# Single operations moved on VectorE and ScalarE, and the stored expert results added by GpSimd

**Profile.** How to read it: one execution, slowest core, us unless ns; L and a number is a source line. 1 busy time by engine, 2 the same in 40 slices (tenths; PEclk the granted TensorE clock), 3 DMA queues, 4 the chain that set the end, 5 groups by cost and what they waited for, 6 DMA issues and landing times.

```text
span 1417.3 us, 20468 instructions
## 1 busy us (share of the span) xinstructions
PE 1404.1 (99%) x7630; PEld 1200.3 (85%) x7630; DVE 1145.3 (81%) x1048; ACT 955.5 (67%) x892; POOL 45.7 (3%) x77
## 2 busy tenths in 40 slices
PE   9999999999999999999999999999999999999997
PEld 8988999999888888888888888888888888888885
DVE  7686554448887999898888889889888888888996
ACT  6556433447466777777777777777777777777775
POOL 2100000000001000000000000000000000000100
PEclk9999999999999999999999999999999999999999
DMA  9753655554427999999999999999999999999993
GB/s 323 250 165 109 206 194 190 182 197 147 158 90 295 370 387 376 378 370 397 370 378 372 377 385 372 390 369 388 379 371 377 376 381 383 371 392 348 332 367 125
DMA packets 207341, 438.91 MB, mean 310 GB/s; under 512 B 7341, under 2 KB 54465, under 8 KB 207282
## 3 DMA queue, kind: packets, MB, share of 16 engines
q1 hardware_dynamic: 202912, 423.65, 82.5%
q0 software_dynamic: 4352, 14.47, 2.9%
q10 hardware_dynamic: 18, 0.01, 0.0%
HBM read 432.32 MB, written 5.78 MB: 309 GB/s over the span
## 4 chain that ended last, share of the span: by engine, by line
PE 96%; DVE 2%; ACT 1%; issue 0%; DMA 0%; ACTq 0%
PE bank L1996 30%; PE bank L1998 29%; PE bank L1997 29%; PE bank L2697 2%; DVE wlo L1171 1%; PE bank L2210 1%; PE bank L2048 1%; PE bank L2604 0%; PE bank L2260 0%; PE bank L2101 0%; PE bank L2076 0%; PE bank L2011 0%; PE bank L2241 0%; ACT prob L870 0%; PE bank L2592 0%
## 5 line engine op out<-in xcount | busy, mean ns | idle before, releaser
L1171 DVE TENSOR_TENSOR wlo<-raw,whi 128x2048 fp32r<-128x2048 f32 x396 | 903.8, 2290 | 158.9 <-ACT whi L713 157.8
L713 ACT CAST whi<-raw 128x2048 fp32r<-128x2048 f32 x396 | 757.1, 1915 | 219.4 <-PE bank L1998 217.9
L1996 PE MATMUL bank<-whi,op_hi 128*128 128x512 f32 (+1 forms) x1160 | 437.6, 377 | 0.8 <-DVE op_lo L1556 0.8
L1998 PE MATMUL bank<-whi,op_lo 128*128 128x512 f32 (+1 forms) x1160 | 430.2, 371 | 0.0
L1997 PE MATMUL bank<-wlo,op_hi 128*128 128x512 f32 (+1 forms) x1160 | 429.6, 370 | 0.0
L1996 PEld LDWEIGHTS bank<-whi,op_hi 128*128 128x128 f32 x1160 | 218.5, 188 | 41.9 <-DVE wlo L1171 4.2
L1998 PEld LDWEIGHTS bank<-whi,op_lo 128*128 128x128 f32 x1160 | 218.5, 188 | 38.0
L1997 PEld LDWEIGHTS bank<-wlo,op_hi 128*128 128x128 f32 x1160 | 218.8, 189 | 35.5
L1996 PE MATMUL bank<-whi,h2T_hi 128*128 128x512 f32 x544 | 213.1, 392 | 0.4
L1997 PE MATMUL bank<-wlo,h2T_hi 128*128 128x512 f32 x544 | 211.9, 389 | 0.0
L1998 PE MATMUL bank<-whi,h2T_lo 128*128 128x512 f32 x544 | 211.8, 389 | 0.0
(11 more groups left out here) (342 smaller groups left out, 771.4 us busy)
## 6 DMA issues: line engine op xcount, KB each, us to landing
raw<-in_w_gate_up_moe_dram SPq DMA_DIRECT2D x223, 1024.0 KB, 7.2
raw<-in_w_down_moe_dram SPq DMA_DIRECT2D x109, 1024.0 KB, 7.4
raw<-in_w_gate_up_dense_dram SPq DMA_DIRECT2D x22, 1024.0 KB, 5.0
raw<-in_w_down_dense_dram SPq DMA_DIRECT2D x11, 1024.0 KB, 5.0
raw<-in_w_in_a_dram SPq DMA_DIRECT2D x10, 1024.0 KB, 13.3
raw<-in_w_out_dram SPq DMA_DIRECT2D x8, 1024.0 KB, 5.9
raw<-in_w_kv_shared_dram SPq DMA_DIRECT2D x6, 1024.0 KB, 5.9
raw<-in_w_q_b_dram SPq DMA_DIRECT2D x4, 1024.0 KB, 5.1
```

The costliest lines, as they stand in the source:

```text
L713: a.copy(whi[:, c % SPLIT, :], src).then_inc(hi_ready, 1)
L1171: d.tensor_tensor(wlo[:, c % SPLIT, :], src, whi[:, c % SPLIT, :].bitcast(F32), ALU.subtract).then_inc(lo_ready, 1)
L1996: m.matmul(dst, sh, mh, start=start and i == 0, stop=False)
L1998: last = m.matmul(dst, sl, mh, start=False, stop=stop and i == n - 1)
```

**Timings so far.**

| | us |
|---|---|
| three timed runs, median (lowest to highest) | 1418.61 (1418.29 to 1419.22) |
| the profiled execution's own time | 1419.1 |
| its span, first to last instruction | 1417.3 |
| TensorE busy | 1404.1 |
| VectorE busy | 1145.3 |
| ScalarE busy | 955.5 |
| GpSimd busy | 45.7 |

**Computes.**

```python
top_val, top_idx = lax.top_k(logits, TOP_K)
gates = jax.nn.softmax(top_val, axis=-1)
combine = jnp.sum(jax.nn.one_hot(top_idx, N_EXPERTS) * gates[..., None], axis=1)
for e in range(N_EXPERTS):
    y = y + combine[:, e:e + 1] * swiglu(t, w_gate_up[e], w_down[e])
```

**Change tried.** GpSimd gets the work of `add_stored`: for each pair of gathered tiles it waits until both have landed, multiplies each by its share in place, waits for its own result, and adds it to `X`. VectorE's `add_stored` goes. In all experts VectorE's low half of G(1,1) moves ahead of `mul(0)`. In the attentions five single operations change place on ScalarE or VectorE.

```diff
@@ gpsimd, after each two gathers
+                pool.wait_ge(back_in, 16 * NT * (i + 1))
+                for t in range(NT):
+                    g.tensor_tensor(hn[:, t, :], hn[:, t, :], share[:, i, t:t + 1].to_broadcast([P, D]),
+                                    ALU.mult).then_inc(back_scaled, 1)
+                    pool.wait_ge(back_scaled, NT * i + t + 1)
+                    g.tensor_tensor(X[:, t, :], X[:, t, :], hn[:, t, :], ALU.add).then_inc(x_added, 1)
@@ scalar, first attention
-                    if s == 8:
+                    if s == 7:
                         copy0(s)
                     for u in ended_in(s):
                         split_until(u + 4)
-                    if s != 8:
+                    if s != 7:
                         copy0(s)
@@ scalar, second attention
-                if i == 7:
+                if i in (1, 7):
                     copy1(i)
                 for g in sets:
                     exp1(g)
-                if i != 7:
+                if i not in (1, 7):
                     copy1(i)
+                if i == 8:
+                    sqrt_table()
...
                 if i:
                     applied_act(i - 1)
-                if i == 8:
-                    sqrt_table()
@@ vector, second attention
                 if i == 2:
                     split_lo(U_KV + 7)
-                if c == 1 and 0 < i < 8:
+                if i == 3:
+                    split_lo(U_KV + 8)
+                if c == 1 and 2 < i < 8:
                     split_lo(unit_of(p) + 3)
@@ vector, experts
-                def add_stored(i, t):
-
-                    dve.wait_ge(back_in, 16 * NT * (i + 1))
-                    dve.wait_ge(x_added, 4 + NT * i)
-                    d.scalar_tensor_tensor(out=X[:, t, :], in0=hn[:, t, :], scalar=share[:, i, t:t + 1],
-                                           in1=X[:, t, :], op0=ALU.mult, op1=ALU.add).then_inc(x_added, 1)
...
+                    lo("G", 1, 1)
                     mul(0)
                     for j in range(1, MOE_STEPS):
                         if j > 1:
                             lo("G", j, 0)
-                        lo("G", j, 1)
+                            lo("G", j, 1)
                         lo("U", j, 0)
...
-                        if 2 <= j <= 5 and final and not ps:
-                            add_stored((j - 2) // NT, (j - 2) % NT)
```

More of the change, by code:

```diff
@@ L420, in build @@
         y_out, back_in, y_half = sem("y_out"), sem("back_in"), sem("y_half")
+        back_scaled = sem("back_scaled")
         rows_ready, rows_out, rows_in = sem("rows_ready"), sem("rows_out"), sem("rows_in")
```

**Effect.** About level: a run takes 0.43% more time than it did.

The changed kernel takes 1425.26 us (median, 1424.93 to 1425.99), the kernel before 1418.61 us (1418.29 to 1419.22): a ratio of 1.0043, 95% interval 1.0032 to 1.0055. The forecast was 1425.8 us, in a range of 1418.5 to 1430.0. The profiled execution took 1425.99 us with a span of 1424.2 us, 6.9 us above the span before, at a granted clock of 0.997.

A forecast was written before the change was run, and what follows sets the result against it. The kernel was taken as bound by TensorE, with VectorE its tight supplier. GpSimd's work adds 11.7 us and removed pauses save 4.5, so 7.2 us more: 1425.8 us, own range 1423 to 1429, stated range 1418.5 to 1430.0.

The forecast's parts named there:

- The part that adds work: Last expert: GpSimd's eight operations hold up VectorE's low halves, so TensorE loses 5.85 us a group, 11.7 us in all.
- The alternation: Last expert: a waiting GpSimd operation gets its turn between two of VectorE's low halves; chance 0.68.
- the recovery between the groups: Last expert: about 12 us, four units, pass between GpSimd's two groups, in which VectorE works its lead back.
- the hold: Time VectorE stands still per GpSimd operation in the last expert: 2.2 us, ends 2.06 and 2.40, 0 if not carried over.
- a rival: No contention for these operations, perhaps as a spread scalar makes the multiply lighter: 1414.1 us, chance 0.12.
- What VectorE makes up: Last expert: VectorE recovers 0.51 us in each of four units, 2.0 us a group, and starts with a 0.95 us lead.
- The stored adds: Last expert: four 1.28 us instructions leave VectorE, saving TensorE 4 x 0.35 = 1.4 us.
- The early low half: G(1,1) split before the first multiply: six looped experts gain 1.4 us, first and last together 0.1; 1.5 us, bounds 0 and 1.8.
- rival 3: Looped experts: the early low half makes the multiply late, a loss of up to 7 x 0.5 us, 1430.8 us; chance 0.04.
- The first attention: Copy 7 moved ahead of a 1.89 us ScalarE cast removes TensorE's 0.8 us wait for it.
- The second attention: Copy 1 moved gains 0.4 us, a low half behind the row maxima 0.2, the earlier square-root table 0.2.
- The table load: Second attention: square-root table loaded before head 3's squares gains 0.2 us (bounds -0.2 and 0.5), no drain assumed.

The follow-up runs named there:

- the adds alone: Kernel before without VectorE's stored adds, GpSimd doing only the four adds to X, multiplies left out: 1422.73 us, ratio 1.0026 to the kernel before.
- the last run above: Against the changed kernel: stored adds on VectorE between G(j,0) and G(j,1), copy 9 moved instead of 7, early low half except expert 0: 1414.52 us.
- the multiplies alone: Kernel before without VectorE's stored adds, GpSimd doing only the four multiplies by the share, adds left out: 1421.28 us, ratio 1.0013.
- those of two full tiles: Kernel before without VectorE's stored adds, GpSimd doing only four multiplies, by X instead of the share: 1423.04 us, ratio 1.0022.

**Why the prediction came out, step by step.**

- **The part that adds work: right in its mechanism, 2.4 us too dear.** Forecast 11.7 us, measured 9.3. The alternation, the exclusion for the whole operation, the free PSUM operations and the recovery between the groups are all in the rows. The term that was mis-sized is the hold: 2.2 us for all eight. The adds had 2.20, the multiplies 1.69. With these the prediction's own sum is 2 x (2 x 1.69 + 2 x 2.20 - 2.0 - 0.95) = 9.7 us, 0.4 above what was measured. The prediction had named the spread scalar as something that might make the multiply lighter, in a rival, and carried nothing of it into the sum. The Trainium skill's lock for the full instruction (SBUF — State Buffer, Who interferes with whom), by which the prediction had worked out a hold of 2.40 us beside its own sum, is borne out as a lock and a little long as a length: for an instruction that takes 2.40 us on its own VectorE was kept waiting 2.20.
- **What VectorE makes up: right for a group of four, not in its parts.** The prediction has 0.51 us a unit and a lead of 0.95. With two operations a group 1.7 us of the hold does not reach TensorE (4.40 held and 2.7 lost for the adds, 3.38 and 1.7 for the multiplies), with four 3.1 us (7.78 and 4.65). The prediction's two figures give 2.0 and 3.0: nearly right for four, 0.3 us a group too much for two, which is most of why the adds alone cost 5.45 us in the steps where 4.7 was expected. An estimate that fits both groups is 0.73 us a unit and a lead of 0.2; why they are so stays open.
- **The stored adds: right.** Forecast 1.4 us, and 1.44 us is what the four steps with an add were above 16.81 before.
- **The early low half: right in the looped experts, wrong in the first.** Forecast 1.5 us in all, measured 0.8 (1.45 less between the first transposes of the first and of the last expert, 0.70 more ahead of them, 0.05 less in the last expert's first step). The six looped experts gave 0.22 to 0.23 us each, as said. Expert 0, which I had put with the last one at 0.1 us without looking at its rows, got the pause of 0.53 us that rival 3 describes. That rival was named for the looped experts, where it did not come.
- **The first attention: wrong, and this is the step of the reasoning that failed.** The prediction says "Copy 7 of the first attention stood behind a 1.89 us cast on ScalarE and TensorE waited 0.8 us for it". The pause is for copy 9. All copies share one source line, and the row of the waits names only the line; I matched it with the copy that the diff moves instead of finding the copy by its time. Forecast -0.8, measured +0.45 (0.76 to 1.21).
- **The second attention: right.** Forecast 0.8 us less. The stretch from the pause at 98 us to the experts has 0.53 us less; with the 0.45 of copy 7 that leaves 0.98. The pauses for copy 1 and for the exponentials are gone, the one for `tok` fell from 0.48 to 0.32, the one for the low half behind it stayed at 0.82. The table load moved without a price: ScalarE's rows of the changed kernel,

```profile
422.82 1.28 ACT L724 ACT_TABLE_LOAD   x1
424.11 0.20 ACT L724 ACTIVATE warm<-warm 128x1 f32<-128x1 f32 x1
424.22 0.29 ACT L901 ACTIVATE tok<-tok 128x128 f32<-128x128 f32 x1
...
425.14 0.21 ACT L908 ACTIVATE o_ss<-o_ss 128x4 f32<-128x4 f32 x1 [0.24 <-DVE o_ss L1545]
```

  show work right behind the load again, no drain, and the root waiting 0.24 us for the variance alone, against the earlier trace rows.

- **Smaller readings.** "13.2 us is all that any better feeding of it could return" does not hold, by the prediction's own next paragraph: waiting hidden in spacing counts as busy. In the last run above TensorE's busy time is 1399.9 us instead of 1404.1. The low half is five sixths of a step's time and nine tenths of what VectorE does in it (13.7 of 15.1 us). And the terms' bounds add up to 1424.0 to 1429.9 us, where the prediction has 1423 to 1429.

Sum of the terms as forecast: 11.7 - 4.5 = +7.2 us. As measured: +9.30 - 1.44 (stored adds) - 0.80 (early low half, with its pause) - 0.53 (attentions), and +0.38 at the start and the end = +6.9 us, the difference of the spans. That the time came out within 0.6 us is luck: one term was too dear by 2.4 us, two were too hopeful by 0.7 and 1.1, and 0.4 came from stretches that the change does not touch. The sign, the place and the mechanism of the large term were right by their reasons.

**What to carry to other kernels.**

Before work goes to an idle GpSimd, look at what VectorE does at that time: if it is an operation with two SBUF inputs, each GpSimd operation on SBUF tiles stops it for nearly its own length (2.20 of 2.40 us here), and the work can cost more than it did where it stood (9.3 us against 1.4). A small operation in a tight stretch is better moved by one place on its own engine. And a wait listed under a line that many instructions share belongs to one of them: find it by its time before crediting a move with it, and look at the first pass of a loop, where a table load can sit, apart from the rest.

**What was not expected of the hardware.**

- GpSimd's operation on one full tile and one spread scalar holds VectorE for 1.69 us per 1024 columns, one on two full tiles for 2.20 us, multiply or add alike (the adds alone, the multiplies alone, and those of two full tiles). The Trainium skill (GPSIMD Engine Reference, Instruction dispatch) puts a two-input body at a floor of about 2.5 cycles an element, since both inputs share one read port; an estimate from that page at its 1.2 GHz clock is 2.13 us for 1024 columns. The hold of two full tiles is near that; the hold with the spread operand is below the floor. How long the multiply with the spread operand takes GpSimd undisturbed, no run shows.
- GpSimd's gathers, which only read a column of offsets, are held up too, as the row at 1341.15 had shown: 2.38 and 2.47 us for one issue of the second pair in the changed kernel, beside low halves, against 0.96 us undisturbed. They cost VectorE nothing that shows: the low halves beside them stay at 2.28 and 2.29 us.
